# Hybrid attention and state-space layer: decay matrices and gate rows made in the column rounds instead of the scan stage

## What was changed

Rounds 2 to 9 of the column stage now make two heads' decay matrices each: the sums of the two heads are loaded broadcast, VectorE subtracts and takes the maximum of the two directions, ScalarE takes the exponential, both make the two masked shares of the step sizes, and VectorE multiplies; the product goes to a new array in HBM. Eight rounds also take one row block of the gate's weights each, and TensorE sums the parts in the last round. The scan stage loads the finished matrices (2 MB) and multiplies them by C B. Further: the first weight tile is split in the front stage; the own tokens' x is loaded at the end of the column stage, and B alone in the scan stage; the context block is loaded and transposed once and used for both directions; the own chunks' products and the forward state's share come before the context block's second use.

```diff
@@ stage_front: ScalarE after tile 16, VectorE after tile 17
+                    act.activation(first_hi[:], first_w[:], ACT.Copy).then_inc(first_done, 1)
...
+                    dve.tensor_tensor(first_lo[:], first_w[:], first_hi[:].bitcast(F32), ALU.subtract).then_inc(
+                        first_split, 1)
@@ stage_columns, SyncE, in the loop that loads the weights
+                    sync.dma_start(pair[:, s], cs_of_head[2 * (j - FIRST_MATRICES) + s].unsqueeze(0).broadcast_to(
+                        [P, 2, OWN])).then_inc(pair_landed[s], 16)
...
+                    sync.dma_start(gate_raw[:], gate_src[k]).then_inc(gate_landed, 16)
...
+            sync.dma_start(own_x[:], dram["xb"][OWN_CELL][:, 0:WIDTH // P]).then_inc(own_x_landed, 16)
@@ TensorE
+            def sum_gate():
+                pe.wait_ge(gate_added, KD)
+                for half in range(2):
+                    pe.matmul(acc[half][0:1, :], keep["one"][:], gate_parts[:, half * 512:(half + 1) * 512], ...)
@@ ScalarE
+            def front_shares(j):
+                for s in range(2):
+                    h = 2 * (j - FIRST_MATRICES) + s
+                    for c in range(OWN_TILES):
+                        act.activation(shares[:, s, c], masks[:, 0], ACT.Copy, scale=cols[:, 0, c, h:h + 1])...
+            def exponentials(j):
+                for s in range(2):
+                    act.wait_ge(least, 2 * (j - FIRST_MATRICES) + s + 1)
+                    act.activation(pair[:, s, 0], pair[:, s, 0], ACT.Exp, scale=-1.0).then_inc(decayed, 1)
...
                 take_x(j, range(0, 2))
                 if last_q is not None:
                     square_q(last_q)
+                if j in matrix_rounds:
+                    front_shares(j)
                 take_x(j, range(2, 4))
                 if j == 0:
                     scan_factors()
+                if j in matrix_rounds:
+                    exponentials(j)
                 if last_q is not None:
                     root_q(last_q)
                 take_x(j, range(4, NB))
@@ VectorE
             for j in range(XB_TILES):
+                if j in matrix_rounds:
+                    differences(j)        # two subtractions of 128x512, two maxima of 128x256
                 if j and q_in[j - 1] is not None:
                     total_q(q_in[j - 1])
                     rotate_q(q_in[j - 1])
                     low_q(q_in[j - 1])
+                if j in matrix_rounds:
+                    dve.wait_ge(masks_landed, 16)
+                    matrices(j)           # four multiply-adds of 128x128, two products of 128x256
...
                 conv(y[:, 0:CONV], flat, j, CONV, tap_done, D_CONV * j, ...)
+                if 1 <= j <= KD:
+                    add_gate(j - 1)       # one multiply-add of 128x1024
@@ stage_ssd
-    starts = [OWN_AT] + [OWN_AT + r * OWN for r in range(1, OTHERS)] + [CTX] + [0, 0]
+    starts = [OWN_AT] + [OWN_AT + r * OWN for r in range(1, OTHERS)] + [CTX, 0]
...
-            def front_weights(c, half):   # 32 activations of 128x128
-            def take_apart(c, d):         # 64 activations of 128x128
-            def decays(c):                # 2 exponentials of 128x2048
-            def mask_products():
-            def lesser(c):
-            def sum_weights(c):           # 32 multiply-adds of 128x128
-            def add_gate(k):
...
             def decay_weights(c):
+                dve.wait_ge(cb_copied, 1)
+                dve.wait_ge(decays_landed, 16)
+                dve.tensor_tensor(w[:, c]..., w[:, c]..., bcast(cb[:, c], ...), ALU.mult).then_inc(w_done, 1)
...
+            from_state(0)
+            from_state(1)
+            for n in range(N, N + PER):
+                outer(n)
+            from_state(2)
+            from_state(3)
```

More of the change, by code:

```diff
@@ L160, in stage_front @@
          lo_done) = [sem("fr_" + x) for x in names]
-        first_landed = sem("fr_first_landed")
+        first_landed, first_done, first_split = [sem(f"fr_first_{a}") for a in ("landed", "done", "split")]
         ada_landed = [sem(f"fr_ada_landed{n}") for n in range(CHUNKS)]
@@ L745, in stage_columns @@
                        for first, rest in ((first_w[:], raw), (first_lo[:], low))]
-        w_hi = sb("w_hi", [P, HI_RING, KD, P], F32R)
+        later_hi = sb("w_hi", [P, HI_RING - 1, KD, P], F32R)
+        w_hi = [first_hi[:]] + [later_hi[:, a] for a in range(HI_RING - 1)]
         cells, y = sb("cells", [P, CELLS, CELL]), sb("y", [P, CELLS * CELL])
@@ L749, in stage_columns @@
         halo = sb("halo", [P, 2, CORES])
+        with nc.sbuf_tensor("cm_own_x", [P, WIDTH // P, OWN], F32) as own_x:
+            pass
         q_work, q_lines = sb("q_work", [P, 4, OWN]), sb("q_lines", [P, OWN])
@@ L853, in _, with load_pairs @@
             sync.dma_start(dram["cs"], cs_rows).then_inc(cs_stored, 16)
-            for i in range(W_RING, len(columns)):
-                load_w(i)
+            gate_src = io["ada_w"].rearrange("o (k p) c -> (o k) p c", p=P)[:, :, 2 * D_MODEL:3 * D_MODEL]
+            gate_before = {round_at[k + 1] + W_RING + 1: k for k in range(KD)}
+            def load_pairs(j):
+                for s in range(2):
+                    sync.dma_start(pair[:, s], cs_of_head[2 * (j - FIRST_MATRICES) + s].unsqueeze(0).broadcast_to(
+                        [P, 2, OWN])).then_inc(pair_landed[s], 16)
@@ new lines, in store_matrices @@
+            def store_matrices(j):
+                for s in range(2):
+                    sync.wait_ge(matrix_done, 2 * (j - FIRST_MATRICES) + s + 1)
+                    sync.dma_start(dram["decay"][:, :, 2 * (j - FIRST_MATRICES) + s],
+                                   pair[:, s, 0].rearrange("p (c t) -> p c t", t=P)).then_inc(matrix_stored[s], 16)
+            pairs_before = {round_at[j - 1] + W_RING + 2: j for j in matrix_rounds}
+            store_before = {round_at[j] + W_RING + 1: j for j in matrix_rounds}
@@ new lines, in _ @@
+            sync.wait_ge(cs_stored, 16)
+            for i in range(W_RING, len(columns)):
+                if i in store_before:
+                    store_matrices(store_before[i])
+                if i in pairs_before:
+                    j = pairs_before[i]
+                    if j == FIRST_MATRICES:
+                        sync.wait_ge(c_tap_done, GROUPS * D_CONV)
+                        sync.dma_start(masks, io["masks"]).then_inc(masks_landed, 16)
+                    for s in range(2):
+                        if j > FIRST_MATRICES:
+                            sync.wait_ge(matrix_stored[s], 16 * (j - FIRST_MATRICES))
+                    load_pairs(j)
+                if i in gate_before:
+                    k = gate_before[i]
+                    sync.wait_ge(gate_added, k)
+                    sync.dma_start(gate_raw[:], gate_src[k]).then_inc(gate_landed, 16)
+                load_w(i)
@@ new lines, in _ @@
+            for s in range(2):
+                sync.wait_ge(matrix_stored[s], 16 * len(matrix_rounds))
+            sync.wait_ge(gate_added, KD)
+            sync.dma_start(gate_row, io["ada_b"][:, 2 * D_MODEL:3 * D_MODEL]).then_inc(bias_landed, 16)
+            sync.wait_ge(gate_done, 2)
+            sync.dma_start(keep["gate_dram"].unsqueeze(0), gate_row).then_inc(gate_stored, 16)
+            sync.wait_ge(gate_stored, 16)
+            sync.wait_ge(y_stored, 16 * (WIDTH // P))
+            sync.wait_ge(hi_stored, 16 * Q_JOBS)
@@ L908, in turn_q @@
                 last.then_inc(turned, 1)
+            def sum_gate():
+                pe.wait_ge(gate_added, KD)
+                for half in range(2):
+                    pe.wait_ge(acc_free, NB * XB_TILES + half + 1)
+                    pe.matmul(acc[half][0:1, :], keep["one"][:], gate_parts[:, half * 512:(half + 1) * 512], start=True,
+                              stop=True).then_inc(gate_summed, 1)
             for j in range(XB_TILES):
@@ L941, in _ @@
                     at, width = (OWN_AT - PAD, CELL) if m < GROUPS else (OWN_AT, OWN)
-                    channel_products(pe, h_hi, h_lo, w_hi[:, w], w_lo[v], small[n % SMALL_BANKS][:, 0:width], at,
+                    channel_products(pe, h_hi, h_lo, w_hi[w], w_lo[v], small[n % SMALL_BANKS][:, 0:width], at,
                                      width).then_inc(small_done, 1)
@@ L945, in _ @@
                     n += 1
+                    if j == XB_TILES - 1 and m == first_plain[j]:
+                        sum_gate()
                 if q_in[j] is not None:
@@ L950, in _ @@
                     pe.wait_ge(small_free, n - SMALL_BANKS + 1)
-                    channel_products(pe, h_hi, h_lo, w_hi[:, w], w_lo[v], small[n % SMALL_BANKS][:, 0:OWN], OWN_AT,
+                    channel_products(pe, h_hi, h_lo, w_hi[w], w_lo[v], small[n % SMALL_BANKS][:, 0:OWN], OWN_AT,
                                      OWN).then_inc(small_done, 1)
@@ L1069, in store_y @@
                               y[:].rearrange("p (b c) -> p b c", c=CELL)[:, :, 0:OWN]).then_inc(y_stored, 16)
+            def front_shares(j):
```

(122 more changed lines are left out.)

161 lines of the change are left out of this document (74 added, 87 removed).

## The computation

```python
mod_l = jax.nn.silu(c) @ ada_w + ada_b           # (1, 3 * 1024)
sh_l, sc_l, g_l = jnp.split(mod_l[:, None, :], 3, axis=-1)
...
# in each direction, in chunks of 128 tokens, 16 heads, 2 groups
a_cs = jnp.cumsum(dt * a_neg)                    # within the chunk
chunk_states = einsum("bcsgn,bgrcs,bcsgrp->bcgrpn", bc, exp(a_cs[-1:] - a_cs), X)
seg = a_cs[..., :, None] - a_cs[..., None, :]
lmat = jnp.exp(jnp.where(tril, seg, -jnp.inf))
cb = jnp.einsum("bclgn,bcsgn->bgcls", cc, bc)
y_diag = einsum("bgrcls,bcsgrp->bclgrp", cb[:, :, None] * lmat, X)   # X = xs * dt
y_off = einsum("bclgn,bgrcl,bcgrpn->bclgrp", cc, jnp.exp(a_cs), entering)
...
new_lat = x_lat + g_l * out_l
```

## Baseline

| what | value |
|---|---|
| median of 3 runs | 1003.57 us |
| profiled execution | 1002.44 us, span 1000.6 us on core 3 |
| spans of the cores | 988.6 to 1000.6 us |
| mean granted TensorE clock, core 3 | 0.916 |
| busy: PE, DVE, ACT, POOL | 854.8, 633.9, 398.7, 177.4 us |
| column stage, about | 197 to 567 us |
| scan stage, about | 567 to 708 us |
| TensorE busy in 300 to 500 us | 195.3 of 200 us |
| TensorE busy in 560 to 700 us | 93.4 of 140 us |

### Profiler output for the unedited kernel

How to read it: one execution, slowest core, us unless ns; L and a number is a source line. 1 busy time by engine, 2 the same in 40 slices (tenths; PEclk the granted TensorE clock), 3 DMA queues, 4 the chain that set the end, 5 groups by cost and what they waited for, 6 DMA issues and landing times. The chain is left out here.

```text
span 1000.6 us, 11706 instructions; the slowest of 8 cores (988.6 to 1000.6 us)
## 1 busy us (share of the span) xinstructions
PE 854.8 (85%) x4389; PEld 622.4 (62%) x4389; DVE 633.9 (63%) x802; ACT 398.7 (40%) x732; POOL 177.4 (18%) x157
## 2 busy tenths in 40 slices
PE   3878789868999999999999485768689999999596
PEld 1268789857888888888888364434434333344285
DVE  2368998424666446744575367858777777776683
ACT  3386566232233434343343256401134444455441
POOL 0000111000000000000000001001336466666450
PEclk9889899979999999999999897878579899999799
DMA  7955212141253324341434489660653634000101
GB/s 219 314 164 181 62 59 75 54 136 44 65 152 84 101 74 127 79 125 54 122 87 126 155 260 294 227 166 0 156 117 109 179 108 132 11 11 6 60 25 42
DMA packets 103107, 114.11 MB, mean 114 GB/s; under 512 B 7273, under 2 KB 88073, under 8 KB 100619
## 3 DMA queue, kind: packets, MB, share of 16 engines
q1 hardware_dynamic: 86187, 96.06, 33.5%
q10 hardware_dynamic: 16864, 17.30, 5.0%
HBM read 88.93 MB, written 24.42 MB: 113 GB/s over the span
## 5 line engine op out<-in xcount | busy, mean ns | idle before, releaser
L708 PE MATMUL cm_acc<-h_hi,cm_w_hi 128*128 128x512 f32 (+1 forms) x400 | 150.0, 375 | 9.2 <-DVE first_lo L85 6.9
L709 PE MATMUL cm_acc<-h_lo,cm_w_hi 128*128 128x512 f32 (+1 forms) x400 | 148.2, 370 | 0.0
L2234 ACT ACTIVATE at_prob<-at_ps_s 128x512 f32<-128x512 f32 x144 | 80.5, 597 | 112.3 <-PE at_ps_s L2125 111.2
L2278 DVE TENSOR_REDUCE at_top<-at_ps_max 128x2 f32<-128x1024 f32 (+1 forms) x80 | 85.5, 1112 | 47.8 <-PE at_ps_max L2145 47.2
L1176 DVE SCALAR_TENSOR_TENSOR cm_y<-cm_cells,cols,cm_y 128x2336 f32<-128x2336 f32 x40 | 105.9, 2646 | 0.4
L710 PE MATMUL cm_acc<-h_hi,cm_w_lo 128*128 128x512 f32 (+1 forms) x280 | 103.1, 368 | 0.0
L708 PEld LDWEIGHTS cm_acc<-h_hi,cm_w_hi 128*128 128x128 f32 x400 | 76.4, 191 | 23.1 <-DVE first_lo L85 7.3
L2081 POOL TENSOR_TENSOR at_sum_pool<-at_sum_pool,at_prob 128x1024 f32<-128x1024 f32 x32 | 77.6, 2426 | 68.8 <-ACT at_prob L2234 67.5
L709 PEld LDWEIGHTS cm_acc<-h_lo,cm_w_hi 128*128 128x128 f32 x400 | 76.5, 191 | 12.0
L2172 PE MATMUL at_ps_o<-at_prob,at_v 128*64 128x512 f32 x288 | 81.1, 645 | 0.0
L708 PE MATMUL cm_small<-h_hi,cm_w_hi 128*128 128x256 f32 (+1 forms) x208 | 60.7, 292 | 7.4 <-issue 6.5
(11 more groups left out here) (282 smaller groups left out, 1976.3 us busy)
## 6 DMA issues: line engine op xcount, KB each, us to landing
cm_w_raw<-in_w_in_dram SPq DMA_DIRECT2D x27, 512.0 KB, 5.0
ow_xb<-xb_t SPq DMA_DIRECT2D x10, 1280.0 KB, 8.0
xb_t<-cm_y ACTq DMA_DIRECT2D x10, 1152.0 KB, 4.8
staging<-in_ada_w_dram SPq DMA_DIRECT2D x4, 2048.0 KB, 24.3
x_low<-in_x_t_dram SPq DMA_DIRECT2D x4, 2048.0 KB, 20.5
ou_early_raw<-in_w_out_dram SPq DMA_DIRECT2D x16, 512.0 KB, 6.9
first_w<-in_w_in_dram SPq DMA_DIRECT2D x9, 512.0 KB, 4.7
ow_sums<-cs_rows SPq DMA_DIRECT2D x2, 2048.0 KB, 19.2
```

Source lines behind the costliest of these rows:

```text
L708: pe.matmul(bank, w_hi[:, k], h_hi[:, k, tok:tok + width], start=(k == 0), stop=False)
L709: pe.matmul(bank, w_hi[:, k], h_lo[:, k, tok:tok + width], start=False, stop=False)
L2234: act.activation(pair_of(st.m, u // 2)[:, u % 2], ps_s[:, (u % 2) * HEADS_Q:(u % 2 + 1) * HEADS_Q], ACT.Exp).then_inc(exp_done, 1)
L2278: dve.tensor_reduce(top[:, r:r + 2, x:x + 1], pair, AX.X, ALU.max).then_inc(chunk_top, 1)
```

## Measured

New time over old: 0.9899, so faster.

| | before | after |
|---|---|---|
| median | 1005.74 us (10 runs) | 994.10 us (10 runs) |
| ratio of the runs | | 0.9899, 95% interval 0.9871 to 0.9926 |
| span of core 3, the slowest | 1000.6 us | 991.5 us |
| spans of all cores | 988.6 to 1000.6 us | 976.5 to 991.5 us |
| mean granted clock, core 3 | 0.916 | 0.922 |

A forecast was written before the change was run, and what follows sets the result against it. TensorE was taken to bound the column rounds, and no engine to be full in the scan stage. Scan about -33 us and columns about +8 gave -25 us: 978.5 us, between 967 and 990.

The forecast's parts named there:

- 8 had been forecast: Column stage: the sum of the forecast's terms there, about +8 us.
- The scan stage: Scan stage: less loading and engine work, an earlier start and a shorter tail, in sum about -33 us.
- The nine pairs of products: Scan stage: first products at about 586, nine blocks at 5.8 us, ending near 642 with waits and half clock.
- the tail: End of the scan stage: it loses the gate's sums, some 2 us more saved.
- The earlier start: Scan stage: own block loaded before the stage begins, so the first transposes start 4 to 5 us earlier.
- The wait before the rotated queries' turn: Column rounds: exponentials and table load ahead of ScalarE's root make TensorE wait about 1.1 us in eight rounds, +9.
- The price of a table load: Column rounds, ScalarE: an exponential needs another table, 1.28 us.
- The first weight tile split early: Column stage start: first weights split a stage earlier give back about 2.5 of TensorE's 6.9 us wait.
- VectorE's new work and the gate's sum: Column stage: about 2.2 us together on VectorE after the rotation, low parts just in time; gate's sum 2 us on TensorE.
- The way to a slower kernel: Columns lose 5 us in eight rounds, the scan's clock stays halved and gives back only 25: 1016 us; slower 0.05.

## Review

### Why the prediction was wrong, point by point

The forecast was 978.5 us, between 967 and 990. The measured 994.1 us lies outside: the sign was right, the size was less than half (11.6 us of 25).

**The main cause.** The change takes 33.4 us out of the scan stage and puts 24 us into what stands before it, where 8 had been forecast. Most of the 24 us is the order on ScalarE: the exponentials of the decay matrices and a table load for them stand ahead of the square root that the queries' rotation waits for, and TensorE's next instruction waits for the rotation. With these exponentials moved behind the root and nothing else changed, rounds 3 to 9 took 226.7 to 227.3 us on every core with an undisturbed clock, as before the change (226.7 to 227.1), instead of 235.9 to 240.8; on the slowest core that is 227.0 instead of 240.5. The fastest execution fell from 992.2 to 981.5 us. The second cause, 4.2 us where a gain of 2.5 was forecast, is that VectorE makes a late weight tile's low part ahead of the decays for which TensorE waits.

**The scan stage: right in sum, in part by luck.** "About -33 us" was forecast, with the start 4 to 5 us earlier as a part of it. From the stage's first transpose to attention it is 102.2 us instead of 135.6, -33.4. The nine pairs of products ran in 54.1 us (56 forecast), the tail gave 3.4 us (2 forecast) and the first blocks 1.5 (none forecast), which together made up for the start that did not come earlier. That the gain comes from the work taken away is argued from TensorE's idle time there, 26.8 us before and 9.3 us now; no run put a part of that work back.

**The earlier start: wrong.** The own x was to be there before the stage begins. It was, and the first transpose came 3.3 us after the stage's first issue instead of 7.5. But the 1 MB load runs beside the last stores of the column stage, and the stage began that much later: 7.5 to 11.0 us after the last column on the eight cores, where it had been 5.5 to 6.2. With only that load moved back into the scan stage, it began after 5.2 to 7.2 us, and on the core compared the first transpose came 3.8 us later after the issue. A transfer was moved ahead of a barrier that its neighbours hold.

**The wait before the rotated queries' turn: mechanism right, term too small.** The slack of 0.84 us, a table load of 1.28 us and 0.6 us of activations gave 1.1 us a round; the trace shows 1.10 us in nearly every one. The step that failed is "TensorE waits about 1.1 us in each of eight rounds: +9". It came to 17.8 us on the slowest core, 13.8 in rounds 3 to 9 and 4.0 up to the turn of round 2. A round grew by 1.3 us at best (235.9 us for seven instead of 226.7), and the slowest core had worse rounds: 3.65 us of wait in round 2, then 5 us at a granted clock of 0.55, and another such fall at a wait of 1.44 us. The sum priced the wait and not the clock that is lost behind it, and it priced a typical core and not the slowest. It also put nothing for a transfer that comes late: in round 2 a weight tile behind the first broadcast loads was split 0.3 to 3.8 us after the queries' first turn, 5.8 us or more ahead of it before the change, and core by core the wait there grew with it from 1.10 to 4.16 us. With the exponentials moved, such a tile left a wait of 0.9 us at most. So both add up in round 2; that the new loads delay the tile was not tested.

**The price of a table load: right.** 1.28 us in every row, the next activation starting 0.01 us after it. The Trainium skill, ScalarE: Activation LUTs, section "What ACT_TABLE_LOAD costs", gives about 1283 ns for the load, and adds a drain for a total of about 2.66 us. The first number agrees; the drain does not show in this trace, where a copy, the load, the exponentials, the next load and the root follow each other within 0.03 us, and the measured 1.28 us is what counts here.

**The first weight tile split early: wrong.** This is the second step that failed. It was to give back 2.5 us of a 6.9 us wait. The wait at the start of the stage fell to 5.3 us, but the next one, before the sums of the decays, grew from 2.2 to 5.2 us. VectorE had a later weight tile's low part ahead of the decays and waited 7.4 us for its data; with the decays made first and nothing else changed, TensorE reached the sums after 16.5 to 19.5 us instead of 23.1 to 25.9. A gain ahead of a second wait was counted as if that wait weren't there: -2.5 was forecast, and the two first stretches took +4.2. These two steps, 17.8 us instead of 9 and 4.2 us instead of -2.5, are what makes 24 us out of 8.

**VectorE's new work and the gate's sum: right.** The multiply-adds and products after the rotation took 2.1 us a round (2.2 forecast), and on the slowest core TensorE waited for a weight's low part for 0.3 us in the whole stage. The gate's sum took 1.88 us of TensorE (2 forecast). In rounds 3 to 9 the new transfers cost TensorE nothing that shows: leaving out about 1 MB of loads a round left its waits at 8.9 us in eight rounds, against 8.8.

**The way to a slower kernel.** It was added up wrongly: eight rounds at 5 us and 25 us given back are +15, 1018.6 us, and not 1016. Its condition did not come about: the new work cost 1.10 us a round at most places, and the scan's mean clock between its first products and the within-chunk ones rose from 0.79 to 0.94.

### What to carry to other kernels

Work put into an engine's idle time is free only if it stands behind what the bounding engine waits for next: here two instructions in another order on ScalarE are worth 10 us or more, with the same work and the same table loads. Before counting a saving, follow the chain to the next wait or barrier: twice here a transfer or a split came sooner, and the wait behind it grew by as much or more. When a wait of TensorE is counted, look also at its clock after the wait, and on the slowest core.

### What was not expected of the hardware

None of the waits of 1.10 us before these transposes, 248 in the traces of all runs, had TensorE's clock fall from 1.00 behind it. Behind a wait of 1.44 us the granted clock of the next windows was 0.85 and 0.81, and behind 3.65 us it was 0.55 for 5 us. But a wait of 2.20 us, on core 1 of the changed kernel, left it at 1.00, so the length of the wait alone does not decide. The broadcast loads of 256 KB took 12.4 us to land (median of eight, 320 to 450 us, core 4), longer than 512 KB of weights beside them, 7.1 us.
